# Gathering the experts' tokens as pieces: two pairs at a time, in place of gathered rows that are turned

## The chip, the cores and the metric

One Trainium2 chip, one NeuronCore. The metric is the device time of one execution in microseconds, as the median of several runs. One execution was also taken by the hardware profiler; the rows below come from it.

## What is computed

Two transformer blocks over 512 tokens of width 1024, in fp32. The change touches only the end of the second: a mixture of 32 experts (4 groups of 8). Each token picks one group and two experts in it. In short:

```python
for g in range(N_GROUPS):                       # 4 groups of 8 experts
    a = einsum('td,edf->tef', t, w_gate[sl])    # D = 1024, f = 256
    u = einsum('td,edf->tef', t, w_up[sl])
    hid = silu(a) * u * combine[:, g, :, None]  # two experts of a token are not 0
    y = y + einsum('tef,efd->td', hid, w_down[sl])
```

## The kernel before, in words

The kernel does not run every token through every expert. It ranks the tokens of each expert and gathers up to 64 of them (`SLOTS`) into slots; a round serves all 32 experts, and as many rounds are run as the fullest expert needs (`rounds`). With the inputs used here there is one round: the trace shows 16 pairs of experts.

**Ahead of the experts.** TensorE turns the normed tokens from channels to token rows, half a row into a PSUM bank at a time (line 1313); ScalarE evicts each half into `H2T` (line 1868), eight evictions, and then writes `H2_HIGH`, the rows rounded to fp32r (line 1872). VectorE writes `H2_LOW`, the rest, in two halves of four (`low_tokens`, line 2600), the second half behind its first picks. `place` (line 2624) compares the rank of each token with the slot numbers and writes `PICKS`, a matrix of 0 and 1, 64 columns for each expert.

**A pair of experts** is `expert_pair` (line 1358) on TensorE, with helpers on ScalarE and VectorE that follow by semaphores:

- gate, then up: 32 fp32 matmuls each (line 1366), the gathered tokens `XE` as weights (64 columns, two experts side by side in the array), 256 columns of expert weights moving;
- `gather` (line 1339) for the next pair: two halves of 8 fp32r matmuls each, picks as weights (128 columns: two experts), 512 columns of token rows moving. The result is token rows in slots;
- two turns of the hidden rows `MH` (line 1374), which VectorE made from Silu (ScalarE, line 1900) and the up result (line 2664);
- `turn_tokens`: ScalarE has copied each gathered half to `TOK` (line 1884); TensorE turns it in eight pieces of every eighth channel (line 1349, read with a step of 8 elements), and ScalarE copies the turned pieces to `XE` (line 1888);
- down: 16 matmuls of 512 columns (line 1387); ScalarE and VectorE copy a half of the result each (lines 1908, 2669), and ScalarE issues the store of 512 KB to `y_scratch` (line 1911).

The weights set the piece order: channel 8p + k of an expert's weights lies on partition p, so piece k of the tokens is every eighth channel from k on.

**What sets the order.** Each engine runs its own list in order. SP issues the weight loads (line 630): two gates, two ups, two downs for a pair, 1 MB each, into six slots. Pair 0 uses `EXPERT_W`, pair 1 the slots `SECOND_W`, which are used that once, every later pair `EXPERT_W` again. A load waits until TensorE has left its slot: gates for `gu_done` of the gate part, ups for `gu_done` of the up part, downs for `down_made`. For pair 3 that is

```python
sp.wait_ge(*((gu_done, 7), (gu_done, 8), (down_made, 4))[part])
```

After the round GpSimd fetches the rows of `y_scratch` by index, and VectorE mixes them.

Of the kernel before, what the change touches and what calls it, by code (L numbers as in the profile page):

```python
# [16 lines left out]
ALU = mybir.AluOpType  # L17
# [137 lines left out]
def build(nc, a, stop=99):  # L155

    with ExitStack() as ctx:
# [145 lines left out]
        PICKS = rounded("picks", offset_of["arena"] + 10240 * 4, 2, 4, 2 * SLOTS)  # L303
        TOK = area(36864, 2, 512)
        TOK_BANK = (7, 0)
        XE = area(8192, 2, 8, 2 * SLOTS)
# [12 lines left out]
        RK, RM = area(15520, 4, 32), area(15648, 4, 34)  # L319
# [64 lines left out]
        tok_copied, tok_turned = sem("tokens_copied"), sem("tokens_turned")  # L384
# [283 lines left out]
        def _(pe):  # L668
# [665 lines left out]
            def gather(value, par, hf):  # L1334

                pe.wait_ge(placed, value)
                for tt in range(4):
                    for i_, x_ in enumerate((H2_LOW, H2_HIGH)):
                        mm = pe.matmul(ps[:, hf, :], PICKS[:, par, tt, :], x_[:, tt, hf * 512:hf * 512 + 512],  # L1339
                                       start=(tt == 0 and i_ == 0), stop=(tt == 3 and i_ == 1))  # L1340
                mm.then_inc(gathered, 1)

            tok_rows = TOK.rearrange("s h c -> s (h c)").rearrange("s (p k) -> s k p", k=KT)

            def turn_tokens(value, hf):

                pe.wait_ge(tok_copied, value)
                for k in range(4):
                    mm = pe.transpose(ps[:, TOK_BANK[hf], k * P:k * P + P], tok_rows[:, hf * 4 + k, :], ident)
                mm.then_inc(tok_turned, 1)  # L1350

            for hf in range(2):
                pe.wait_ge(h2_low, 4 * hf + 4)
                gather(2, 0, hf)
            for hf in range(2):
                turn_tokens(2, hf)

            def expert_pair(pair, j, weights, full_, loaded):
                pe.wait_ge(xe_ready, pair * 2 + 2)
                for part in range(2):  # L1360
                    for k in range(KT):
                        for e in range(2):
                            if k == 0:
# [3 lines left out]
                                           XE[:, j, k, e * SLOTS:(e + 1) * SLOTS], w[:, k, :],  # L1367
                                           start=(k == 0), stop=(k == KT - 1))
                    mm.then_inc(gu_done, 1)
                gather(pair * 2 + 4, 1 - j, 0)  # L1370
                gather(pair * 2 + 4, 1 - j, 1)
# [4 lines left out]
                turn_tokens(pair * 2 + 4, 0)  # L1376
                turn_tokens(pair * 2 + 4, 1)
# [11 lines left out]
                mm.then_inc(down_made, 1)  # L1389

# [1352 lines left out]
```

## Time and profile before

| what | value |
|---|---|
| median of 3 runs | 2370.18 us (2367.09 to 2373.69) |
| profiled execution, its own time | 2371.32 us |
| its span, first to last instruction | 2369.5 us |
| TensorE matmuls, busy | 2126.9 us (90%) |
| VectorE, ScalarE, GpSimd, busy | 1117.7, 713.0, 220.8 us |
| moved by DMA | 292.99 MB, 124 GB/s over the span |

The span is what the rows' times count from. A busy TensorE is not one at its peak, since matmuls overlap; the time from one group's start to the next group's start says more. The page gives a mean DMA rate over stages that have little in common; the rate of a stage is in the windows.

### The profile page before, as it was taken

How to read it: one execution, taken by the hardware profiler on the slowest of the kernel's cores; microseconds unless marked ns; L12 is line 12 of the kernel's file. 1: busy time of each engine (PE TensorE's matmuls, PEld its weight loads, DVE VectorE, ACT ScalarE, POOL GpSimd, SP SyncE). 2: the span in 40 equal slices, each digit the busy share in tenths (PEclk: the TensorE clock that was granted, in tenths of full speed). 3: DMA queues.
4: the chain of work that ended last, by engine and by line, in shares of the span. 5: the costliest groups of instructions: out<-in, count | busy, mean ns of one | idle time of the engine just before them, and what ended most of it. 6: DMA issues, size and time to landing. Idle time of an engine off the chain costs nothing.

```text
span 2369.5 us, 41679 instructions
## 1 busy us (share of the span) xinstructions
PE 2126.9 (90%) x17962; PEld 1483.2 (63%) x17962; DVE 1117.7 (47%) x2005; ACT 713.0 (30%) x1093; POOL 220.8 (9%) x104
## 2 busy tenths in 40 slices
PE   7968787878989999988989999989899999799994
PEld 5364646464436889765668888868555687456652
DVE  4444444443756555345567774263455633511113
ACT  2322222221231222354343332252244622422221
POOL 0020202020000000000123443420000000000001
PEclk9999899999989999999999999999999999799998
DMA  8201010102547566100423332244120232579994
GB/s 259 83 10 54 4 47 11 47 12 86 158 154 235 172 193 187 54 1 27 134 71 89 101 94 84 94 103 104 34 80 17 64 97 94 226 286 401 403 408 170
DMA packets 215532, 292.99 MB, mean 124 GB/s; under 512 B 7304, under 2 KB 191536, under 8 KB 207184
## 3 DMA queue, kind: packets, MB, share of 16 engines
q1 hardware_dynamic: 210784, 274.85, 34.6%
q0 software_dynamic: 2288, 7.44, 1.5%
q10 hardware_dynamic: 2304, 8.39, 0.9%
q8 instruction: 126, 2.06, 0.4%
q14 instruction: 30, 0.25, 0.0%
HBM read 279.84 MB, written 10.81 MB: 123 GB/s over the span
## 4 chain that ended last, share of the span: by engine, by line
PE 78%; DVE 8%; DMA 5%; ACT 4%; issue 4%; SPq 1%; POOL 0%; POOLq 0%; DVEq 0%; ACTq 0%
PE ps L682 12%; PE ps L1154 10%; PE ps L995 8%; PE ps L783 6%; PE ps L963 6%; PE ps L1185 5%; PE ps L1366 4%; DMA ring<-in_w_up 3%; PE ps L1019 3%; PE ps L1213 3%; PE ps L1049 2%; PE ps L876 2%; PE ps L1065 2%; PE ps L1136 2%; PE ps L1339 2%
## 5 line engine op out<-in xcount | busy, mean ns | idle before, releaser
L682 PE MATMUL ps<-hT,ring 128*128 128x512 f32 (+1 forms) x480 | 212.7, 599 | 3.1 <-ACT hT L1439 2.4
L783 PE MATMUL ps<-arena 64*64 64x64 f32 x6144 | 137.7, 231 | 52.4 <-issue 30.1
L1942 POOL TENSOR_TENSOR w_low<-ring,w_high 128x2048 fp32r<-128x2048 f32 x22 | 101.8, 4626 | 820.4 <-ACT w_high L1683 820.4
L682 PEld LDWEIGHTS ps<-hT,ring 128*128 128x128 f32 (+1 forms) x480 | 89.8, 189 | 120.3 <-issue 117.6
L783 PEld LDWEIGHTS ps<-arena 64*64 64x64 f32 x6144 | 121.6, 142 | 66.6 <-issue 57.5
L1154 PE MATMUL ps<-h_high,w_low 128*128 128x512 f32 x352 | 140.2, 398 | 6.6 <-DVE h_low L2381 6.5
L1154 PE MATMUL ps<-h_high,w_high 128*128 128x512 f32 x352 | 140.3, 399 | 0.0
L1154 PE MATMUL ps<-h_low,w_high 128*128 128x512 f32 x352 | 138.8, 394 | 0.0
L2268 DVE CUSTOM_DVE_ANT_0 arena<-ps,arena 128x256 f32<-128x256 f32 (+3 forms) x160 | 66.9, 468 | 124.4 <-PE ps L1065 124.3
L1469 ACT ACTIVATE arena<-ps 128x512 f32<-128x512 f32 x104 | 61.3, 597 | 193.2 <-PE ps L783 193.2
L1366 PE MATMUL ps<-ring,arena 128*64 128x256 f32 x960 | 111.3, 380 | 4.2 <-DMA ring<-in_w_up 3.3
L2403 DVE TENSOR_TENSOR rstd<-arena 128x512 f32<-128x512 f32 x22 | 98.5, 4478 | 17.5 <-ACT arena L1725 17.5
L995 PE MATMUL ps<-h_high,w_low 128*128 128x512 f32 x256 | 102.6, 401 | 2.6 <-issue 2.6
L682 PE MATMUL ps<-arena,ring 128*128 128x512 f32 (+1 forms) x208 | 95.2, 613 | 8.3 <-DVE arena L2489 5.1
L1366 PEld LDWEIGHTS ps<-ring,arena 128*64 128x64 f32 x960 | 74.8, 137 | 44.1 <-issue 7.7
L995 PE MATMUL ps<-h_low,w_high 128*128 128x512 f32 x256 | 102.1, 399 | 0.0
L995 PE MATMUL ps<-h_high,w_high 128*128 128x512 f32 x256 | 101.8, 398 | 0.0
L1625 ACT ACTIVATE arena<-arena,small 128x384 f32<-128x384 f32 (+6 forms) x96 | 68.0, 708 | 111.0 <-DVE small L2276 111.0
L783 PE MATMUL ps<-const,arena 64*64 64x64 f32 x2304 | 60.1, 243 | 37.0 <-DVE arena L2144 20.3
L1935 POOL TENSOR_TENSOR arena<-arena,const 128x512 f32<-128x512 f32 x40 | 49.9, 1270 | 460.4 <-PE ps L783 460.4
L2018 DVE SCALAR_TENSOR_TENSOR arena<-arena,small 128x256 f32<-128x256 f32 x168 | 81.4, 484 | 14.8 <-DMA arena<-in_w_ada 9.1
L1720 ACT ACTIVATE arena<-ps,cols 128x512 f32<-128x512 f32 x44 | 34.2, 778 | 159.1 <-PE ps L1154 159.1
(423 smaller groups left out, 4404.5 us busy)
## 6 DMA issues: line engine op xcount, KB each, us to landing
ring<-in_w_in SPq DMA_DIRECT2D x54, 1024.0 KB, 5.3
arena<-in_w_ada SPq DMA_DIRECT2D x80, 512.0 KB, 4.0
arena<-in_w_down SPq DMA_DIRECT2D x32, 1024.0 KB, 9.2
ring<-in_w_gate SPq DMA_DIRECT2D x30, 1024.0 KB, 9.9
ring<-in_w_up SPq DMA_DIRECT2D x30, 1024.0 KB, 11.1
ring<-in_w_up SPq DMA_DIRECT2D x44, 512.0 KB, 4.7
ring<-in_w_down SPq DMA_DIRECT2D x8, 1024.0 KB, 5.1
y_scratch<-arena ACTq DMA_DIRECT2D x16, 512.0 KB, 8.0
```

The lines of the kernel that those rows point to most:

```text
L682: mm = pe.matmul(dst, w[:, k, hf * P:hf * P + width], rhs(k), start=(start and k == 0), stop=(stop and k == kts - 1))
L783: mm = pe.matmul(ps[o, bank + s, c % 4 * C:c % 4 * C + C], tmp[s][l][r, cc], eye64[r] if x is eye64 else tmp[s][x][r, cc], start=(i == 0), ...
L963: mm = pe.matmul(ps[:, bank, :], w_[:, k, hf * P:hf * P + P], x_, start=(k == 0 and i_ == 0), stop=(k == n_ - 1 and i_ == 2))
L995: mm = pe.matmul(ps[:, bank, :], w_[:, k, hf * P:hf * P + P], x_[:, k, :], start=(k == 0 and i_ == 0), stop=(k == KT - 1 and i_ == 2))
L1019: mm = pe.matmul(ps[:, hh % 4, tt * 256:tt * 256 + 256], x_[:, k, tok:tok + P], w_[:, k, :], start=(k == 0 and i_ == 0), stop=(k == KT - 1 ...
L1154: mm = pe.matmul(ps[:, (2 * (m - first) + g) % 4, :], w_[:, k, :], x_[:, k, :], start=(k == 0 and i_ == 0), stop=(k == KT - 1 and i_ == 2))
L1185: mm = pe.matmul(ps[:, hh % 4, :], w_[:, k, hf * P:hf * P + P], x_, start=(kt == 0 and i_ == 0), stop=(kt == FT - 1 and i_ == 2))
L1213: mm = pe.matmul(ps[:, o % 4, :], w_[:, k, hf * P:hf * P + P], x_[:, k, :], start=(k == 0 and i_ == 0), stop=(k == KT - 1 and i_ == 2))
L1366: mm = pe.matmul(ps[e * SLOTS:(e + 1) * SLOTS, 2 + part, 0:256], XE[:, j, k, e * SLOTS:(e + 1) * SLOTS], w[:, k, :], start=(k == 0), stop= ...
L1942: pool.tensor_tensor(W_LOW[:, slot_, :], ring[:, slot_, :], W_HIGH[:, j % 2, :].bitcast(F32), ALU.subtract).then_inc(w_low, 1)
L2018: ins = stt(ACC[:, j % 5, :], w[:, k, :], c[k], ACC[:, j % 5, :], ALU.mult, ALU.add)
L2403: tt(val, sil[:, jj % 2, :], cvt[jj % 2][1], ALU.mult).then_inc(dve_link, 1)
```

## The change

The evictions of the turned tokens write them in piece order (all of piece 0, then piece 1, and so on), so that 128 channels of a piece lie side by side. The gathering is the other way round: the token rows of one piece are the weights, and the picks of four experts (256 columns) move. Its result stands as `XE` wants it, so `TOK`, its copies and the turns are gone. A step is now two pairs (`j` = 0, 1): during one step the eight pieces of the next are gathered, 0 and 1, then 2 and 3, around the hidden rows' turns of the even pair, 4 and 5 around those of the odd one, 6 and 7 behind the odd pair's down matmuls. `XE` has two sets of four quarters (two pieces each); ScalarE copies a quarter when both its pieces stand. The gathering of the first step stands whole ahead of pair 0. Loops of TensorE and ScalarE have four pairs in a turn. The diff, with layout lines and repeats cut:

```diff
 H2_LOW = rounded("h2_low", offset_of["arena"] + 4096 * 4, 4, D)
-PICKS = rounded("picks", offset_of["arena"] + 10240 * 4, 2, 4, 2 * SLOTS)
-TOK = area(36864, 2, 512)
-TOK_BANK = (7, 0)
-XE = area(8192, 2, 8, 2 * SLOTS)
+PICKS = rounded("picks", offset_of["arena"] + 10240 * 4, 4, 4 * SLOTS)
+XE = [[area(at, 2, 4 * SLOTS) for at in (8192, 8704, 9216, 9728)], [area(at, 2, 4 * SLOTS) for at in (36864, 37376, 15872, 32768)]]
 SG, MH, MHT = area(11264, 256), area(11520, 256), area(11776, 2, 2 * SLOTS)
...
     rounds = pe.value_load(NRD[0:1, 0:1].bitcast(I32), min_val=1, max_val=T // SLOTS)
-    def gather(value, par, hf):
-        pe.wait_ge(placed, value)
+    def gather(k):
         for tt in range(4):
             for i_, x_ in enumerate((H2_LOW, H2_HIGH)):
-                mm = pe.matmul(ps[:, hf, :], PICKS[:, par, tt, :], x_[:, tt, hf * 512:hf * 512 + 512],
+                mm = pe.matmul(ps[:, k // 2 % 2, k % 2 * 256:k % 2 * 256 + 256], x_[:, tt, k * P:k * P + P], PICKS[:, tt, :],
                                start=(tt == 0 and i_ == 0), stop=(tt == 3 and i_ == 1))
-        mm.then_inc(gathered, 1)
-    tok_rows = TOK.rearrange("s h c -> s (h c)").rearrange("s (p k) -> s k p", k=KT)
-    def turn_tokens(value, hf):
-        pe.wait_ge(tok_copied, value)
-        for k in range(4):
-            mm = pe.transpose(ps[:, TOK_BANK[hf], k * P:k * P + P], tok_rows[:, hf * 4 + k, :], ident)
-        mm.then_inc(tok_turned, 1)
-    for hf in range(2):
-        pe.wait_ge(h2_low, 4 * hf + 4)
-        gather(2, 0, hf)
-    for hf in range(2):
-        turn_tokens(2, hf)
-    def expert_pair(pair, j, weights, full_, loaded):
-        pe.wait_ge(xe_ready, pair * 2 + 2)
+        if k % 2:
+            mm.then_inc(gathered, 1)
+    pe.wait_ge(h2_low, 8)
+    pe.wait_ge(placed, 4)
+    for k in range(KT):
+        if k in (4, 6):
+            pe.wait_ge(xe_ready, k // 2 - 1)
+        gather(k)
+    def expert_pair(step, j, par, pair, weights, full_, loaded):
+        if j == 0:
+            pe.wait_ge(xe_ready, step * 4 + 3)
         for part in range(2):
             for k in range(KT):
+                if j == 0 and part == 0 and k == 6:
+                    pe.wait_ge(xe_ready, step * 4 + 4)
                 for e in range(2):
...
                     mm = pe.matmul(ps[e * SLOTS:(e + 1) * SLOTS, 2 + part, 0:256],
-                                   XE[:, j, k, e * SLOTS:(e + 1) * SLOTS], w[:, k, :],
+                                   XE[par][k // 2][:, k % 2, (2 * j + e) * SLOTS:(2 * j + e + 1) * SLOTS], w[:, k, :],
                                    start=(k == 0), stop=(k == KT - 1))
             mm.then_inc(gu_done, 1)
-        gather(pair * 2 + 4, 1 - j, 0)
-        gather(pair * 2 + 4, 1 - j, 1)
+        if j == 0:
+            pe.wait_ge(placed, step * 4 + 8)
+            gather(0)
+            gather(1)
+        else:
+            pe.wait_ge(xe_ready, step * 4 + 5)
+            gather(4)
         pe.wait_ge(mhid, pair + 1)
...
         mm.then_inc(hid_turned, 1)
-        turn_tokens(pair * 2 + 4, 0)
-        turn_tokens(pair * 2 + 4, 1)
+        if j == 0:
+            gather(2)
+            gather(3)
+        else:
+            gather(5)
         pe.wait_ge(hid_ready, pair + 1)
...
         mm.then_inc(down_made, 1)
-    expert_pair(0, 0, EXPERT_W, expert_full, 16)
-    expert_pair(1, 1, SECOND_W, second_full, 16)
-    with pe.Fori(1, rounds * 8) as q:
-        for j in range(2):
-            expert_pair(q * 2 + j, j, EXPERT_W, expert_full, q * 32 + j * 16)
+        if j:
+            pe.wait_ge(xe_ready, step * 4 + 6)
+            gather(6)
+            gather(7)
+    expert_pair(0, 0, 0, 0, EXPERT_W, expert_full, 16)
+    expert_pair(0, 1, 0, 1, SECOND_W, second_full, 16)
+    for j in range(2):
+        expert_pair(1, j, 1, 2 + j, EXPERT_W, expert_full, 32 + 16 * j)
+    with pe.Fori(1, rounds * 4) as q:
+        for par in range(2):
+            for j in range(2):
+                expert_pair(q * 2 + par, j, par, q * 4 + (2 * par + j), EXPERT_W, expert_full, q * 64 + (32 * par + 16 * j))
+    pe.wait_ge(xe_ready, rounds * 32 + 4)
     for tt in range(4):
...
         act.wait_ge(h2_made, g + 1)
-        act.activation(H2T[:, g // 2, g % 2 * 512:g % 2 * 512 + 512], ps[:, 4 + g % 2, :], ACT.Copy).then_inc(h2_ready, 1)
+        act.activation(H2T[:, g // 2, :].rearrange("s (k p) -> s p k", k=KT)[:, g % 2 * 64:g % 2 * 64 + 64, :],
+                       ps[:, 4 + g % 2, :].rearrange("s (p k) -> s p k", k=KT), ACT.Copy).then_inc(h2_ready, 1)
     act.wait_ge(h2_ready, 8)
...
     ybuf = a["y_scratch"].rearrange("(e t) d -> t e d", t=2 * SLOTS)
-    def copy_tokens(value, hf):
+    def tokens(value, par, quarter):
         act.wait_ge(gathered, value)
-        act.activation(TOK[:, hf, :], ps[:, hf, :], ACT.Copy).then_inc(tok_copied, 1)
-    def tokens(value, par, hf):
-        act.wait_ge(tok_turned, value)
-        act.activation(XE[:, par, 4 * hf:4 * hf + 4].rearrange("p k s -> p (k s)"), ps[:, TOK_BANK[hf], :],
-                       ACT.Copy).then_inc(xe_ready, 1)
-    copy_tokens(1, 0)
-    copy_tokens(2, 1)
-    tokens(1, 0, 0)
-    tokens(2, 0, 1)
+        act.activation(XE[par][quarter].rearrange("p k s -> p (k s)"), ps[:, quarter % 2, :], ACT.Copy).then_inc(xe_ready, 1)
+    for quarter in range(4):
+        tokens(quarter + 1, 0, quarter)
     with act.Fori(0, rounds) as r:
-        with act.Fori(0, 8) as i:
-            for j in range(2):
-                pair = r * 16 + i * 2 + j
+        with act.Fori(0, 4) as i:
+            for par, j in ((0, 0), (0, 1), (1, 0), (1, 1)):
+                pair = r * 16 + i * 4 + (2 * par + j)
+                quarters = r * 32 + i * 8 + (4 * par + 5)
                 act.wait_ge(gu_done, pair * 2 + 3)
                 act.activation(SG, ps[:, 2, 0:256], ACT.Silu).then_inc(silu_m, 1)
-                copy_tokens(pair * 2 + 3, 0)
-                copy_tokens(pair * 2 + 4, 1)
-                tokens(pair * 2 + 3, 1 - j, 0)
-                tokens(pair * 2 + 4, 1 - j, 1)
+                tokens(quarters + 2 * j, 1 - par, 2 * j)
+                if j == 0:
+                    tokens(quarters + 1, 1 - par, 1)
                 act.wait_ge(down_made, pair + 2)
-                act.wait_ge(y_stored[j], r * 128 + i * 16 + 16)
+                act.wait_ge(y_stored[j], r * 128 + i * 32 + (16 * par + 16))
                 act.activation(YO[:, j, 0:512], ps[:, 4, :], ACT.Copy).then_inc(copied["A"], 1)
...
                 act.wait_ge(copied["D"], pair + 2)
-                act.dma_start(ybuf[:, bass.ds(i * 2 + j, 1), :].rearrange("t e d -> t (e d)"),
+                act.dma_start(ybuf[:, bass.ds(i * 4 + (2 * par + j), 1), :].rearrange("t e d -> t (e d)"),
                               YO[:, j, :]).then_inc(y_stored[j], 16)
+                if j:
+                    tokens(quarters + 3, 1 - par, 3)
         for tt in range(4):
...
     lk.done(ts(RM[:, :, 0:32], RM[:, :, 0:32], far, None, ALU.add))
-    lk.done(ts(RM[:, :, 32:34], RM[:, :, 0:2], -float(SLOTS), None, ALU.add))
+    lk.done(ts(RM[:, :, 32:36], RM[:, :, 0:4], -float(SLOTS), None, ALU.add))
     ts(SINK[:, 4:5], ZERO, 1.0, None, ALU.add).then_inc(copied["D"], 1)
...
     ts(SINK[:, 8:9], ZERO, 1.0, None, ALU.add).then_inc(gu_done, 2)
-    def place(col_, par, second):
+    def place(col_, which):
         rank_ = RM[:, :, col_:col_ + 1] if isinstance(col_, int) else RM[:, :, bass.ds(col_, 1)]
-        tt(PICKS[:, par, :, second * SLOTS:(second + 1) * SLOTS], SLOT_NO.unsqueeze(1).broadcast_to([P, 4, SLOTS]),
+        tt(PICKS[:, :, which * SLOTS:(which + 1) * SLOTS], SLOT_NO.unsqueeze(1).broadcast_to([P, 4, SLOTS]),
            rank_.broadcast_to([P, 4, SLOTS]), ALU.is_equal).then_inc(placed, 1)
-    place(0, 0, 0)
-    place(1, 0, 1)
+    for which in range(4):
+        place(which, which)
     low_tokens(1)
...
                 pair = r * 16 + i * 2 + j
-                dve.wait_ge(down_made, pair + 1)
-                for second in range(2):
-                    place(i * 4 + (2 * j + 2 + second), 1 - j, second)
+                if j == 0:
+                    dve.wait_ge(gathered, r * 32 + i * 4 + 4)
+                    for which in range(4):
+                        place(i * 4 + (4 + which), which)
                 dve.wait_ge(gu_done, pair * 2 + 4)
...
                 dve.tensor_copy(YO[:, j, 512:D], ps[:, 5, :]).then_inc(copied["D"], 1)
-        dve.wait_ge(placed, r * 32 + 34)
+        dve.wait_ge(placed, r * 32 + 36)
         ts(RM, RM, -float(SLOTS), None, ALU.add).then_inc(round_link, 1)
```

## Rows read from the trace of the kernel before

**Rows 1.** The page's slices: GB/s that the DMA engines moved, 40 slices.

```profile
GB/s 259 83 10 54 4 47 11 47 12 86 158 154 235 172 193 187 54 1 27 134 71 89 101 94 84 94 103 104 34 80 17 64 97 94 226 286 401 403 408 170
```

**Rows 2.** The chain that ended last: start us, us, engine, output, line, instructions.

```profile
912.03 11.41 PE ps L1019 x96
...
2050.90 5.30 PE ps L1339 x16
...
2058.77 7.13 PE ps L1366 x64
...
2075.22 6.91 PE ps L1366 x64
...
2082.13 3.89 PE ps L1339 x16
...
2091.43 6.91 PE ps L1366 x64
...
2107.65 6.93 PE ps L1366 x64
...
2313.86 3.67 PE ps L1366 x30
...
2323.25 3.61 PE ps L1387 x16
```

**Rows 3.** Windows: us, busy by engine, granted TensorE clock, DMA share, GB/s.

```profile
2050.90:2058.80 7.90, 6.48 (x26) 4.96 (x26) 6.74 (x13) 2.35 (x5) 0.00 (x0) 0.81 0.01 2
2107.70:2313.90 206.20, 197.10 (x1308) 125.96 (x1304) 28.39 (x63) 47.80 (x80) 0.00 (x0) 1.00 1.00 401
2125.00:2142.00 17.00, 15.22 (x100) 9.26 (x98) 1.21 (x4) 3.95 (x6) 0.00 (x0) 1.00 1.01 418
2158.70:2175.39 16.69, 15.93 (x104) 9.71 (x102) 1.91 (x5) 4.16 (x7) 0.00 (x0) 1.00 1.01 417
2192.50:2209.51 17.01, 15.56 (x102) 10.25 (x100) 1.54 (x4) 3.95 (x6) 0.00 (x0) 1.00 1.02 420
2142.50:2143.00 0.50, 0.50 (x8) 0.32 (x6) 0.50 (x2) 0.35 (x1) 0.00 (x0) 1.00 0.28 115
2146.00:2146.50 0.50, 0.50 (x8) 0.40 (x6) 0.00 (x0) 0.00 (x0) 0.00 (x0) 1.00 0.81 188
```

**Rows 4.** Timeline of SP's DMA queue around pair 5: start us, us.

```profile
2132.80 0.81 SPq L630 DMA_DIRECT2D ring<-in_w_up  x2
2142.09 0.90 SPq L630 DMA_DIRECT2D arena<-in_w_down  x2
```

**Rows 5.** Timeline ahead of the expert stage: evictions of tokens, picks, differences.

```profile
2040.27 0.60 ACT L1868 ACTIVATE arena<-ps 128x512 f32<-128x512 f32 x1 [0.72 <-PE ps L1313]
...
2042.07 0.60 ACT L1868 ACTIVATE arena<-ps 128x512 f32<-128x512 f32 x1 [0.35 <-PE ps L1313]
...
2050.01 0.75 DVE L2624 TENSOR_TENSOR picks<-arena 128x256 fp32r<-128x256 f32 x2
...
2050.68 2.49 DVE L2600 TENSOR_TENSOR h_low<-arena,h_high 128x512 fp32r<-128x512 f32 x4
```

**Rows 6.** Weight loads, one line of the kernel each: ns min/median/max, first and last start.

```profile
L1019 PEld LDWEIGHTS ps<-w_low,h_high x192: 187/188/192, 876.0 to 946.4; 128*128 128x128 f32 x192
...
L1349 PEld LDWEIGHTS ps<-const,arena x136: 185/193/207, 2056.9 to 2322.9; 128*128 128x128 f32 x136
...
L1374 PEld LDWEIGHTS ps<-const,arena x32: 138/138/139, 2069.4 to 2321.2; 128*128 128x128 f32 x32
```

**Rows 7.** Timeline inside pairs: the multiply, hidden rows' turns, a store's issue.

```profile
2082.17 0.42 DVE L2664 TENSOR_TENSOR arena<-ps,arena 128x256 f32<-128x256 f32 x1 [5.36 <-PE ps L1366]
...
2085.84 0.38 PE L1374 MATMUL ps<-const,arena 128*128 128x128 f32 x2
...
2143.20 0.34 ACTq L1911 DMA_DIRECT2D y_scratch<-arena  x1
```

More of the change, by code:

```diff
@@ L317, in build @@
         SEL, F1, F2 = [area(15136 + 128 * i_, 4, 32) for i_ in range(3)]
-        RK, RM = area(15520, 4, 32), area(15648, 4, 34)
+        RK, RM = area(15520, 4, 32), area(15648, 4, 36)
         NRD, SINK = area(15844, 4), area(15848, 12)
@@ L383, in build @@
         h2_high, h2_low = sem("h2_high_made"), sem("h2_low_made")
-        tok_copied, tok_turned = sem("tokens_copied"), sem("tokens_turned")
         logits_copied, logits_turned = sem("logits_copied"), sem("logits_turned")
```

## The prediction, made before the changed kernel ran

> **What bounds the kernel now.** I read the page's slices first, then the chain that ended last, then the windows by pair, then the queue of SP. In the slices the transfers stand at 401 to 408 GB/s in slices 37 to 39 and nowhere else [rows 1]: that is the expert stage, the one that the change touches. In the chain one pair of experts is 64 matmuls for gate and up, 16 for gathering, a stretch in which the pieces are copied and turned, and 16 for down (3.6 us), 16.21 us from one pair to the next (2075.22 to 2091.43) [rows 2]. So far it looks like TensorE's stage. The windows correct that. From 2107.7 to 2313.9 us the transfers' share is 1.00, at 401 GB/s, 82.7 MB in 206.2 us; three pairs in it ran at 418, 417 and 420 GB/s [rows 3], so others must have run well below 401. A pair moves 6.29 MB of weights and stores 0.52 MB, 6.81 MB: at 418 GB/s that is 16.3 us. So two bounds lie within 0.1 us of each other, 16.2 for TensorE and 16.3 for the queue, and the stage pays for their meeting: it averages 16.86 us (13 pairs from 2107.65 to 2326.86) [rows 2].
>
> How it pays can be seen once. The six weight slots are reloaded as TensorE leaves them: gates after the gate matmuls, up after the up matmuls, down after the down matmuls. SP issues the up loads of pair 5 at 2132.80 and the down loads of pair 5 only at 2142.09, 9.3 us later [rows 4]; in between the queue runs dry, and the window at 2142.5 moves 115 GB/s [rows 3]. Those 9.3 us are the gathering, the copying and turning, and the down matmuls.
>
> **The change, part by part.** All is set against the profiled execution, 2371.32 us for a span of 2369.5 us; that is 1.1 us over the median of 2370.18.
>
> Prologue. All eight pieces of two pairs are now gathered before pair 0. DVE places four picks instead of two, +0.75 us, so its four differences for the second half end at 2053.9 instead of 2053.2 [rows 5], and TensorE waits for all of them: it starts at 2054.0, where it started at 2050.90 [rows 2]. It then runs 64 matmuls of 256 columns. Their price is in another stage: 96 of that shape, each with its own load of 188 ns, took 11.41 us, 0.119 us each [rows 2, 6]; I take 0.12, 7.7 us. The granted clock was 0.81 over 2050.9 to 2058.8, so some 3.0 us of it were at 1.2 GHz [rows 3]; TensorE comes from as long a pause again, so I add half of that, 1.4. Pair 0 starts at 2063.1 instead of 2058.77: +4.3. The copies and turns that stood at the end of the old prologue are gone, and three of the four new copies lie under the gathering of the next piece; the fourth is first needed 12 matmuls into the gates, 1.3 us, against 0.60 for a copy of this size [rows 5].
>
> Evictions in piece order. The eight evictions of the turned tokens now write each group of 8 values 512 bytes apart. No row has such a write. Two evictions and their turns take 1.80 us (2040.27 to 2042.07) [rows 5], one eviction being 0.60. Nearest in kind is a strided read: the weight load of the old turns, from rows 32 bytes apart, took 193 ns where the turn of the hidden rows took 138 [rows 6]. With that factor, 1.4, an eviction takes 0.84; five of the eight stand in the chain (the others run beside a turn), 5 x 0.24 = 1.2 us. Bounds: nothing (ScalarE may write at any stride as fast), and doubled, 5 x 0.6 = 3.0. I take 1.2, by the row in kind. The Trainium skill, SBUF — State Buffer, section Specifications, speaks against this edit: an SBUF line holds 16 bytes, and an access pattern that hits each line once pays for every crossing. By that rule the upper half of the bounds is likelier and the sum below ends nearer -7.3 than -9.1; without it, at -10.3. The weight loads agree with the rule; for a write no row here decides.
>
> The pairs. Gate and up stay, 6.91 us; down stays, 3.6 [rows 2]. Gathering stays in columns (64 x 256 for two pairs, where it was 32 x 512), 32 x 0.12 = 3.84 us per pair. The eight turns of pieces and the waits for their copies go; the two turns of the hidden rows stay, some 0.3 [rows 7]. Each extra break between the two kinds of matmul I cost at 0.1 (an estimate: 16 gathering matmuls took 3.89 us, 32 of half the columns at 0.119 make 3.81) [rows 2]. An even pair is then 6.91 + 3.84 + 0.3 + 3.6 + 0.1 = 14.8 us, an odd one, with one break more, 14.9: 1.4 and 1.3 less. The multiply that the hidden rows wait for took 0.42 us from 2082.17, the gathering began at 2082.13 [rows 2, 7]; even the single piece (0.96 us) in front of it in an odd pair covers that, and the piece behind covers the copy of the turned rows, also 0.42 by shape. That cover is thin: if it fails, it costs some 0.3 us in odd pairs.
>
> Moved and added waits. Pieces 6 and 7 are gathered behind the odd pair's down matmuls, 1.9 us; their copy stands on ScalarE behind its half of the result and the issue of the store, which in one pair came at 2143.20, 1.1 us after the down loads' issue, and took 0.34 [rows 4, 7]. So ScalarE is free at +1.5, the piece is there at +2.0, copied at +2.7, and needed at +3.3 (1.9 plus 12 gate matmuls). Nothing, with 0.5 us in hand; behind it on ScalarE stands only the next pair's Silu, due at +5.4. The store itself is issued no later. DVE's new wait (the gathering of all pieces before four new picks) holds the picks, the multiply and two copies behind it, and TensorE would wait for the picks; they are due 9 us after the down matmuls and ready after some 4. Nothing. ScalarE drops two copies of 0.60 in each pair; it was not on the path but through the turns. SP's queue issues the same loads in the same order.
>
> The start of the train. Pairs 0 to 2 give 1.4 + 1.3 + 1.4 = 4.1 us. The down loads of pair 3, from which the queue no longer rests, are issued 4.3 + 1.2 - 4.1 = 1.4 us later than at 2107.7.
>
> The train. Between the up and down loads' issues lie now 7.9 us in an even and 6.1 in an odd pair instead of 9.3, and TensorE, at 14.8, is well under the queue's 16.3. So the queue should not run dry: the 82.7 MB at 418 GB/s take 197.8 us, and with the same 1.2 us of start 199.0 instead of 206.2: -7.2. Bounds: 0 (the dips are not from dryness), and -8.1 at 420 GB/s.
>
> The tail. From the last up loads' landing, 2313.86, to the last down matmul, 2326.86, were 13.0 us [rows 2]. Now 3.67 + 1.06 + 0.3 + 1.06 + 3.6 = 9.7; the unused pieces 6 and 7 lie under the store. -3.3.
>
> Sum: +1.4 - 7.2 - 3.3 = **-9.1 us**; profiled execution 2362.2, median 2361.1.
>
> **The rivals.**
> A. The queue hides it. If the dips come from stores that cross loads and not from a dry queue, they stay. Then +1.4 - 3.3 = -1.9: 2368.3. For it: the share, and 188 GB/s at 2146.0, when loads were queued again, 2.8 us behind a store's issue [rows 3, 7]. Against: three whole pairs with their stores at 417 to 420 [rows 3].
> B. A heavier prologue: evictions at the doubled price, or the clock low for all 64 matmuls (+6.3). The earlier queue doesn't give it back. -9.1 + 1.8 to 6.3 = -7.3 to -2.8: 2362.9 to 2367.4. Against: the clock rose within 3 us of the old start.
> C. Slower: weights bind the gathering. Half as many columns behind every load: if a load of 188 ns can't hide under 107 ns of columns, a gathering matmul takes 0.19. Prologue 64 x 0.19 = 12.2 and some 0.5 for the slow clock, so +7.9, and the evictions' +1.2; a pair 6.91 + 6.0 + 0.5 + 3.6 = 17.0: +0.8 in each of three, +0.15 in each of thirteen, -3.0 for the pieces behind the last down matmuls: +10.5, 2380.7. It decides from 0.17 us on, where a pair passes the queue's 16.3. Against: the 0.119 with equal loads [rows 2, 6].
> D. The change doesn't do what it says: the fourth copy of pieces comes late, or the thin covers fail, so that a pair is as long as before. Then +1.4 + 4.1 with no train, tail -2: about +3.5, 2373.7.
>
> **How the numbers follow.** Forecast 0.56, A 0.24, B 0.10, C 0.04, D 0.06. 0.3% is 7.1 us, about what a measurement of this kernel tells from no change. The forecast's own range, -12.6 (no strided price, no slow clock, 420 GB/s) to -5.5 (eviction doubled, three quarters of the train), 2357.6 to 2364.7, passes 7.1 in some nine of ten cases by my reading: faster 0.50 and 0.03 of B. A, the rest of the forecast and of B, and half of D are the same: 0.40. Slower: C and the half of D in which the waits cost more than the lost gain, 0.07. The range, down to 2357.5 and up to 2369.5, takes in the forecast, A and B.
>
> **What would show it.** Right: pair 0 at about 2063; pairs 1 to 3 some 14.8 us apart; from pair 4 on 16.3 us with 1.4 us of waiting for up loads in each; no window near 115 GB/s; gathering matmuls 0.12 apart. Wrong: windows after each store as low as before (A); evictions over 1 us (B); 0.19 (C); TensorE waiting for ScalarE's pieces at the seventh gate matmul pair (D).

## The result, and the profile after

Over 20 runs of each, the changed kernel has a median of 2369.38 us (2361.12 to 2375.34), the kernel before 2373.88 (2367.09 to 2380.82). The ratio is 0.9984, with a 95% interval of 0.9976 to 0.9992: by the ratio 3.8 us faster (1.9 to 5.7), 0.16%, where 9.1 us were forecast. (The forecast set its 2361.1 us against the 2370.18 of three runs; over 20 runs the kernel before lies 3.7 us higher, so the differences are what can be compared, not the times.) The profiled execution took 2365.7 us (span 2363.9) against 2371.32, 5.6 less. Of that, 0.9 us lie ahead of the change: the router's first matmul begins at 2020.18, where it began at 2021.07. So the change shows -4.7 us in the trace, and the forecast has to be held against that.

First the chain that ended last, of the changed kernel: start us, us, engine, output, line, instructions.

```profile
2055.10 10.07 PE ps L1335 x64
2065.17 7.06 PE ps L1358 x64
2072.23 2.11 PE ps L1335 x16
...
2080.06 6.91 PE ps L1358 x64
...
2094.99 7.06 PE ps L1358 x64
...
2109.87 6.93 PE ps L1358 x64
2117.25 13.85 DMA ring<-in_w_up
2131.14 3.68 PE ps L1358 x30
2135.27 11.58 DMA ring<-in_w_up
...
2306.46 9.82 DMA arena<-in_w_down
2316.41 3.67 PE ps L1387 x16
...
2342.39 3.67 PE ps L1408 x16
```

The reader is to see three things against [rows 2]. The gathering stands whole ahead of pair 0, which starts at 2065.17: 44.99 us after the router's first matmul, where it was 37.70, so +7.3 (forecast +5.5). Pairs 0 to 2 take 14.89, 14.93 and 14.88 us, as forecast. And from pair 3 on the chain no longer runs through TensorE: it goes through the loads of up weights. TensorE waits for the queue, which the wait view says directly (engine, line, awaited; us, times, longest us):

```profile
PE ps L1358 <- DMA ring<-in_w_up: 7.1, 12, 1.8
PE ps L1387 <- DMA arena<-in_w_down: 3.4, 7, 0.6
```

Then the start, as a timeline. One row with x2 or x4 holds so many instructions back to back.

```profile
2039.92 1.94 ACT L1875 ACTIVATE arena<-ps 128x512 f32<-128x512 f32 x2 [0.32 <-PE ps L1310]
2042.17 3.74 ACT L1875 ACTIVATE arena<-ps 128x512 f32<-128x512 f32 x4 [0.31 <-PE ps L1310]
...
2051.22 1.42 DVE L2628 TENSOR_TENSOR picks<-arena 128x256 fp32r<-128x256 f32 x4
2052.56 2.49 DVE L2604 TENSOR_TENSOR h_low<-arena,h_high 128x512 fp32r<-128x512 f32 x4
2055.10 0.58 PE L1335 MATMUL ps<-picks,h_low 128*128 128x256 f32 x1 [5.97 <-DVE h_low L2604]
```

Four evictions in 3.74 us are 0.94 each, where they took 0.60 [rows 5]. These last four run without a gap: there ScalarE, not the turns, sets the pace; the first four still alternate with turns. Counted from the router, the last eviction ends 1.9 us later than in the kernel before. TensorE has waited 5.97 us when the gathering begins. The windows show what it meets there (columns as in [rows 3]):

```profile
2055.10:2060.00 4.90, 4.90 (x23) 4.90 (x24) 3.74 (x9) 0.60 (x1) 0.00 (x0) 0.50 0.02 3
2060.00:2065.20 5.20, 5.20 (x45) 5.07 (x46) 2.57 (x6) 1.19 (x2) 0.00 (x0) 1.00 0.00 0
2109.90:2310.10 200.20, 190.04 (x1404) 122.29 (x1400) 27.78 (x61) 30.97 (x53) 0.00 (x0) 1.00 1.01 413
2110.00:2112.00 2.00, 2.00 (x22) 1.35 (x20) 0.69 (x1) 0.59 (x1) 0.00 (x0) 1.00 0.40 88
2117.90:2302.90 185.00, 175.10 (x1285) 113.46 (x1285) 25.97 (x58) 28.92 (x49) 0.00 (x0) 1.00 1.02 417
```

For 4.9 us the granted clock is 0.50, 1.2 GHz, and a gathering matmul comes every 0.21 us; then 2.4 GHz and every 0.12. The train of transfers takes 200.2 us instead of 206.2, at 413 GB/s instead of 401, and at 417 once its first 8 us are over. The queue's issues show why. SP, start us, us:

```profile
2116.82 0.82 SPq L627 DMA_DIRECT2D ring<-in_w_up  x2
2123.20 0.90 SPq L627 DMA_DIRECT2D arena<-in_w_down  x2
...
2134.84 0.81 SPq L627 DMA_DIRECT2D ring<-in_w_up  x2
2142.66 0.90 SPq L627 DMA_DIRECT2D arena<-in_w_down  x2
```

Up to down is 6.4 us in an odd and 7.8 in an even pair, where it was 9.3 in every pair [rows 4]. Cut into windows of 1 us, the 185 us from 8 us behind pair 3's start hold eleven below 300 GB/s in the kernel before and one in the changed kernel (ten to thirteen and none or one, as the windows are placed).

The ledger of the profiled execution: +3.1 at the start of the train (+7.3 less the 4.2 of pairs 0 to 2), -6.0 in the train, -3.0 in the tail (10.0 us where 13.0 were), and +1.2 behind the last down matmul, where nothing was forecast; -4.7 in all.

### The profile page after: what moved, and what is told of

Same layout as the page of the kernel before. It is cut to its first block, busy times and chain, and to the rows that moved or that the text cites. A ratio compares the mean times of both kernels' runs of the same rounds, so it can differ in the third digit from the quotient of the medians.

```text
span 2363.9 us, 41980 instructions
## 1 busy us (share of the span) xinstructions
PE 2122.3 (90%) x18130; PEld 1485.9 (63%) x18130; DVE 1119.3 (47%) x2007; ACT 693.6 (29%) x1057; POOL 221.3 (9%) x104
## 3 DMA queue, kind: packets, MB, share of 16 engines
q1 hardware_dynamic: 210784, 274.85, 34.5%
## 4 chain that ended last, share of the span: by engine, by line
PE 75%; DVE 8%; DMA 8%; ACT 4%; issue 4%; SPq 1%; POOL 0%; POOLq 0%; DVEq 0%; ACTq 0%
PE ps L679 12%; PE ps L1151 10%; PE ps L992 8%; PE ps L780 6%; PE ps L960 6%; DMA ring<-in_w_up 6%; PE ps L1182 5%; PE ps L1016 3%; PE ps L1210 3%; PE ps L1358 3%; PE ps L1046 2%; PE ps L873 2%; PE ps L1062 2%; PE ps L1133 2%; DVE arena L2272 2%
## 5 line engine op out<-in xcount | busy, mean ns | idle before, releaser
L780 PE MATMUL ps<-const,arena 64*64 64x64 f32 x2304 | 59.2, 241 | 38.3 <-DVE arena L2148 20.3
L1151 PEld LDWEIGHTS ps<-h_high,w_low 128*128 128x128 f32 x352 | 66.3, 188 | 26.7 <-issue 6.8
```

Of the source, the lines that this page charges most:

```text
L780: mm = pe.matmul(ps[o, bank + s, c % 4 * C:c % 4 * C + C], tmp[s][l][r, cc], eye64[r] if x is eye64 else tmp[s][x][r, cc], start=(i == 0), ...
L1151: mm = pe.matmul(ps[:, (2 * (m - first) + g) % 4, :], w_[:, k, :], x_[:, k, :], start=(k == 0 and i_ == 0), stop=(k == KT - 1 and i_ == 2))
```

## The experiments

All times below are of one profiled execution for each kernel. "Start" counts from the router's first matmul, since the stages ahead of it differ by some us from one execution to the next. The ratio is to the kernel before, from timed runs, with its 95% interval.

| kernel | first gathering matmul | gathering | pair 0 | pair 3 to last down matmul | ratio |
|---|---|---|---|---|---|
| before | +29.8 | - | +37.7 | 219.2 | 1 |
| changed | +34.9 | 10.07 | +45.0 | 210.2 | 0.9984 (0.9976 to 0.9992) |
| contiguous | +32.8 | 9.40 | +42.2 | 212.0 | 0.998 (0.9964 to 0.9996) |
| read_strided | +32.7 | 9.41 | +42.1 | 210.0 | 0.9969 (0.9953 to 0.9985) |
| early | +32.6 | 9.60 | +42.2 | 210.4 | 0.9975 (0.996 to 0.9991) |
| warm | +34.9 | 7.94 | +42.8 | 211.6 | 0.9989 (0.9974 to 1.0005) |
| all_three | +30.4 | 7.91 | +38.3 | 211.9 | 0.996 (0.9944 to 0.9976) |
| gap | +34.5 | 10.11 | +44.6 | 218.2 | 1.0037 (1.0019 to 1.0055) |
| late | +34.5 | 10.12 | +44.6 | 213.3 | 1.0003 (0.9985 to 1.0021) |
| no_stores | +34.5 | 10.11 | +44.6 | 195.6 | - |
| deep_mid | +34.9 | 9.98 | +44.9 | 206.7 | 0.9976 (0.9961 to 0.999) |
| before_deep_mid | +29.8 | - | +37.7 | 210.8 | 0.997 (0.9957 to 0.9983) |
| deep_all | +30.4 | 7.91 | +38.3 | 213.6 | 0.9948 (0.9928 to 0.9968) |

### The price of the strided eviction

contiguous:

```diff
-act.activation(H2T[:, g // 2, :].rearrange("s (k p) -> s p k", k=KT)[:, g % 2 * 64:g % 2 * 64 + 64, :],
-               ps[:, 4 + g % 2, :].rearrange("s (p k) -> s p k", k=KT), ACT.Copy).then_inc(h2_ready, 1)
+act.activation(H2T[:, g // 2, g % 2 * 512:g % 2 * 512 + 512], ps[:, 4 + g % 2, :], ACT.Copy).then_inc(h2_ready, 1)
```

> The changed kernel with the eviction of the turned tokens written as before, each half a row in one run (the piece order is left out, so the tokens of the output are mixed up; the work is the same). Theory 1, the strided write has a price and the evictions are on the path: one eviction back from about 0.94 to 0.60 us, two evictions in 1.80 us instead of 1.9, the last one ends some 1.9 us earlier, the first gathering matmul some 1.9 us earlier against the router's matmuls, and the time falls by 1.5 to 2. Rival, the gathering waits for something else (ranks, picks): evictions at 0.60, the first gathering matmul within 0.5 us of where it was, no gain.

read_strided keeps the piece order and swaps which side of the copy is strided:

```diff
-act.activation(H2T[:, g // 2, :].rearrange("s (k p) -> s p k", k=KT)[:, g % 2 * 64:g % 2 * 64 + 64, :],
-               ps[:, 4 + g % 2, :].rearrange("s (p k) -> s p k", k=KT), ACT.Copy).then_inc(h2_ready, 1)
+act.activation(H2T[:, g // 2, :].rearrange("s (k p) -> s k p", k=KT)[:, :, g % 2 * 64:g % 2 * 64 + 64],
+               ps[:, 4 + g % 2, :].rearrange("s (p k) -> s k p", k=KT), ACT.Copy).then_inc(h2_ready, 1)
```

> The changed kernel with the same piece order, made by the other side of the copy: ScalarE reads PSUM every eighth value and writes eight runs of 64 values. Theory 1, the price lies in writing SBUF 512 bytes apart: evictions at 0.60 to 0.65 us, first gathering matmul 1.5 to 1.9 us earlier, time lower by the same. Rival, it lies in any stride, or in the count of short runs: 0.85 us or more, and no gain.

The timeline of read_strided, ScalarE's evictions:

```profile
2038.82 0.60 ACT L1875 ACTIVATE arena<-ps 128x512 f32<-128x512 f32 x1 [0.26 <-PE ps L1310]
2039.77 0.60 ACT L1875 ACTIVATE arena<-ps 128x512 f32<-128x512 f32 x1 [0.35 <-PE ps L1310]
2040.62 0.60 ACT L1875 ACTIVATE arena<-ps 128x512 f32<-128x512 f32 x1 [0.26 <-PE ps L1310]
```

An eviction is back at 0.60 us, with gaps again in front of it, both without the piece order and with the order made on the reading side. The first gathering matmul comes 2.2 us earlier in both than in the changed kernel, and 1.8 earlier than in gap, late and no_stores below, whose start is the changed kernel's. So the price is in the write, 512 bytes from one value to the next; reading PSUM 32 bytes apart costs ScalarE nothing. The Trainium skill, SBUF — State Buffer, section Specifications, says that an access pattern that touches a 16-byte line only once is slowed: for this write the trace agrees, 0.94 against 0.60. Theory 1 stands, and read_strided is the same change without the price.

### The wait for all differences, and the clock

early:

```diff
-pe.wait_ge(h2_low, 8)
+pe.wait_ge(h2_low, 4)
 pe.wait_ge(placed, 4)
 for k in range(KT):
+    if k == 4:
+        pe.wait_ge(h2_low, 8)
```

> The changed kernel, but the first four pieces wait only for the first four differences, which hold them; the last four pieces wait for all eight. Theory: the first gathering matmul comes where the picks end, 2.4 us earlier (2052.6 where it was 2055.1), the 64 matmuls take the same 10 us or a little more if the clock rises a fixed time behind the start, pair 0 starts 2.0 to 2.5 us earlier and the time falls by 2. Rival, the clock rises at the same moment of the stage and not a fixed time behind the start of work: the matmuls before it cost double, pair 0 starts only 1.2 us earlier. Second rival, the last four differences are late for piece 4: a wait of over 0.3 us there.

warm:

```diff
+for i_ in range(13):
+    pe.matmul(ps[:, 2, 0:P], ident, ident, start=True, stop=True)
 pe.wait_ge(h2_ready, 8)
```

> The changed kernel with 13 matmuls of the unit matrix (128 columns, fp32, result unused) on TensorE in the pause ahead of the gathering, some 0.43 us each at 1.2 GHz, 5.6 us of a pause of 6.0. Theory, the gathering ran 4.9 us at 1.2 GHz because TensorE came out of a pause: the granted clock is 1.00 when it starts or within 1 us of it, the 64 matmuls take 7.7 to 8.3 us instead of 10.07, pair 0 and the end come about 2 us earlier. Rival, the clock follows something else: still some 5 us at 1.2 GHz and 10 us for the gathering; or the added matmuls run over and cost up to 1 us.

The timeline of early and then that of warm, TensorE around the first gathering matmul:

```profile
2051.78 0.55 PE L1335 MATMUL ps<-picks,h_low 128*128 128x256 f32 x1 [3.65 <-DVE picks L2630]
```

```profile
2057.24 5.10 PE L1328 MATMUL ps<-const 128*128 128x128 f32 x26
2063.39 0.39 PE L1338 MATMUL ps<-picks,h_low 128*128 128x256 f32 x1 [1.06 <-DVE h_low L2607]
```

In early the gathering follows the picks, 2.3 us sooner after the router, with no wait at piece 4; pair 0 starts 2.8 us sooner. In warm the gathering starts where it did, but at 2.4 GHz from its first matmul (0.23 us to the next, then 0.12), and takes 7.94 us instead of 10.07. TensorE worked through the pause and the clock rose within it: the windows of warm, columns as before.

```profile
2057.40:2061.00 3.60, 3.60 (x18) 3.60 (x18) 3.23 (x16) 1.35 (x6) 0.00 (x0) 0.50 0.00 0
2061.00:2062.00 1.00, 1.00 (x10) 1.00 (x9) 1.00 (x2) 0.00 (x0) 0.00 (x0) 0.83 0.00 0
...
2063.40:2071.30 7.90, 7.90 (x66) 7.77 (x66) 5.63 (x9) 1.79 (x3) 0.00 (x0) 1.00 0.00 0
```

So the gathering pays 2.1 us here for starting at the lower clock, and work in the pause ahead takes that away. How long the lower clock lasts from the first gathering matmul on differs: 4.9 us in the changed kernel, 3.8 in early, 3.4 in contiguous and read_strided, 3.0 in the kernel before. It does not follow the length of the pause. This is contiguous, its first gathering matmul and a window of 3.4 us from there:

```profile
2052.47 0.58 PE L1335 MATMUL ps<-picks,h_low 128*128 128x256 f32 x1 [6.44 <-DVE h_low L2603]
2052.50:2055.90 3.40, 3.40 (x16) 3.40 (x17) 2.24 (x9) 0.00 (x0) 0.00 (x0) 0.51 0.02 5
```

It had waited longer than the changed kernel, 6.44 us against 5.97, and was slow for 1.5 us less. Both ideas of early's expectation miss: the clock rose 3.8 us behind the start and not 4.9, and at +36.4 us and not at +39.8. What sets the length stays open.

By the time, none of the four single edits is told apart from the changed kernel: all their intervals overlap with its 0.9976 to 0.9992, and in warm, at 0.9989, nothing of the 2.1 us shows. What they show, they show in the traces.

all_three is read_strided, early, 8 of the warm-up matmuls, and 60 more ahead of the turns of the mixed rows:

```diff
+for i_ in range(60):
+    pe.matmul(ps[:, 6, 0:P], ident, ident, start=True, stop=True)
 for tt in range(4):
     pe.wait_ge(mixed[tt], rounds)
```

> The changed kernel with four edits: piece order by reading PSUM every eighth value, the first four pieces gathered behind the first four differences, 8 matmuls of the unit matrix in the pause ahead of the gathering, and 60 of them (some 0.21 us each) in the pause ahead of the turns of the mixed rows. If the terms measured one by one add up, counted from the router's first matmul: first gathering matmul at +30.3 (it was +34.9), the 64 of them in 7.9 to 8.6 us (10.07), pair 0 at +38.2 to +39 (+45.0), the train and the tail as they were to 1.5 us, the last 16 turns of mixed rows in 2.3 us instead of 3.67; in all 7 to 9 us less than the changed kernel and 11 to 13 less than the kernel before, a ratio of 0.995. Rival: the queue of weights takes the gain back, since pair 3's down loads are then issued earlier but the train runs at its own rate from a later moment: pair 0 early, and less than half of it left at the last down matmul.

The start comes as summed: gathering at +30.4, pair 0 at +38.3, 6.7 us sooner than in the changed kernel. The time falls less, 5.7 us by the two ratios: pair 3 to the last down matmul takes 211.9 us. The queue does not simply take an earlier start back: the five kernels with one and the same expert stage (contiguous, read_strided, early, warm, all_three) lie between 210.0 and 212.0 whatever their start, 211.2 on the mean, and the changed kernel's 210.2 was one of the short ones. With one trace of each kernel and a spread of 2 us, though, that the queue takes back up to 1 us is not ruled out. The last 16 turns of mixed rows took 2.29 us here; in deep_all, with the same 60 matmuls ahead of them, 3.30, so these do not always keep the clock up.

### The 1.2 us behind the last down matmul

The changed kernel's last turns took 3.67 us at 1.2 GHz. In the kernel before they were these, by its timeline:

```profile
2348.94 2.29 PE L1401 MATMUL ps<-const,arena 128*128 128x128 f32 x16 [0.95 <-DVE arena L2643]
```

In the variants of the changed kernel that leave this place alone the same 16 took 2.92 (contiguous), 3.67 (read_strided, early and no_stores), 2.77 (warm), 3.18 (gap), 3.68 (late) and 2.50 us (deep_mid), and 3.49 in before_deep_mid, which has none of the change. So the 1.2 us are the clock at that moment, which differs from trace to trace. That the change has no part in it is likely, but with one trace of the kernel before it is not shown.

### What empties the queue

gap and late add the same twelve unused gathering matmuls to every pair, once between the up and the down matmuls, once behind the down matmuls:

```diff
+for i_ in range(6):
+    for x_ in (H2_LOW, H2_HIGH):
+        pe.matmul(ps[:, 7, 0:256], x_[:, i_ % 4, 0:P], PICKS[:, i_ % 4, :], start=True, stop=True)
```

> The changed kernel with 12 more gathering matmuls (result unused, 0.12 us each, 1.44 us) in every pair between the up and the down matmuls, behind the pieces gathered there. A pair is 16.3 us on TensorE again, and between the issues of up and down loads lie 9.3 us in even and 8.1 in odd pairs. Theory, the dips of before come from a queue that runs dry while TensorE sits between up and down: the windows below 300 GB/s come back, the train (pair 3's start to the last up loads' landing) takes 203 to 206 us instead of 200.2. Rival, the dips of before came from the stores or from copies and turns: the train stays within 1 us of 200. In both theories pairs 0 to 2 cost 4.3 and the tail 1.4 more.

> The same 12 added matmuls, 1.44 us in every pair, but behind the down matmuls. TensorE's pair is 16.3 us as well, while the issues of up and down loads stay 7.8 and 6.6 us apart. If it is the time between up and down that empties the queue, the train stays at 200 to 201.5 us. If it is that a pair on TensorE is as long as on the queue, the train is as long as with the added matmuls between up and down, 203 to 206. Pairs 0 to 2 cost 4.3 more, the tail nothing or up to 1.4 in an even pair.

The wait view of TensorE in the train, first of gap, then of late:

```profile
PE ps L1358 <- DMA ring<-in_w_up: 3.3, 4, 1.4
PE ps L1393 <- DMA arena<-in_w_down: 1.8, 1, 1.8
```

```profile
PE ps L1358 <- DMA ring<-in_w_up: 0.9, 1, 0.9
```

and three windows of gap, the 185 us of the train and two dips:

```profile
2123.80:2308.80 185.00, 179.89 (x1367) 122.18 (x1367) 25.13 (x56) 27.81 (x47) 0.00 (x0) 1.00 0.99 401
2150.80:2151.80 1.00, 1.00 (x12) 0.69 (x10) 0.63 (x1) 0.50 (x1) 0.00 (x0) 1.00 0.53 102
...
2220.80:2221.80 1.00, 1.00 (x12) 0.69 (x10) 0.68 (x1) 0.55 (x1) 0.00 (x0) 1.00 0.23 90
```

With the matmuls in the gap, up to down is 9.3 us again in even pairs, fourteen windows of 1 us lie below 300 GB/s, the rate is back at 401, and the stretch takes 218.2 us, nearly the 219.2 of before. With the same matmuls behind the down matmuls the rate is 409, and the stretch takes 213.3, 16.7 us a pair (pair 3 starts at 2107.93, pair 15 at 2308.27) where TensorE alone needs 16.5 (pairs 0 to 2), with 0.9 us of waiting and half as many low windows, seven (six to ten as they are placed, against eleven to fifteen in gap). Against the pace of its own pairs 0 to 2, gap loses 7.7 us from pair 3 to pair 15, the kernel before 7.1, late 2.2. Equal work and equal stores, the added matmuls 5 us apart: what counts is the time between up and down, and neither copies nor turns are needed to bring the dips back. (The number given for late, 200 to 201.5 us, was set wrong: 16.5 us a pair on TensorE exceed the queue's 16.3 and hide what the queue could do. What tells is the waiting.)

no_stores leaves out the 16 stores. `y_scratch` is filled at the start of the program in their place, which puts the router's first matmul 25 us later; so only the stretch from pair 3 on is read here, and the time of its single run is not.

```diff
-act.dma_start(ybuf[:, bass.ds(i * 4 + (2 * par + j), 1), :].rearrange("t e d -> t (e d)"),
-              YO[:, j, :]).then_inc(y_stored[j], 16)
+act.activation(SINK[:, 2 + j:3 + j], ZERO, ACT.Copy).then_inc(y_stored[j], 16)
```

> The changed kernel without the 16 stores of results (a result that stands in y_scratch from the start of the program is mixed in their place; what is left out is the stores). A pair then moves 6.29 MB. If stores cost the queue only their bytes, the train goes at 413 to 418 GB/s, 15.05 to 15.2 us a pair, just over the 14.9 of TensorE: some 184 to 187 us from pair 3's start to the last up loads' landing instead of 200.2. If stores that cross loads cost more than their bytes, the rate rises to 425 GB/s or more and TensorE's 14.9 becomes the bound, 181 to 183 us.

In the chain of no_stores pair 3 and pair 15 begin here:

```profile
2134.99 6.93 PE ps L1359 x64
...
2317.36 7.25 PE ps L1359 x64
```

That is 15.2 us a pair (182.37 / 12), 6.29 MB in 15.2 us, 414 GB/s: without stores the queue moves bytes at the rate that it has with them (413 and 417), so a store costs its bytes and no more. TensorE, at 14.9, is near enough that a higher rate would show only in part; that half of the question stays open. It also shows the size of what the queue hides: with 1.25 us less to move, the pair is 1.1 us shorter.

### The same gain without the change

deep_mid gives the queue more to do: gates and ups of odd pairs stay in the second set of slots, so that they load a pair earlier.

```diff
+def gates_ups(q, quad, j, part):
+    _, w, c_ = PARTS[part]
+    sp.wait_ge(gu_done, (q * 2 + j) * 2 + part - 1)
...
+        expert_load((EXPERT_W, SECOND_W)[j][i_], w, c_, bass.ds(quad * 4 + (2 * j + e), 1), (expert_full, second_full)[j][i_])
...
+gates_ups(q, quad, j, 0)
+downs_before(q, quad, last, j)
+gates_ups(q, quad, j, 1)
```

> The changed kernel with a deeper queue of weights: gates and ups of odd pairs go on using the second set of slots, which the changed kernel uses only for pair 1, so that they can be loaded a pair earlier; the down loads of the pair ahead are issued behind the ups (pairs 4 to 7) or between gates and ups (from pair 8 on). Theory, the changed kernel is bound by the queue: TensorE needs 14.9 us a pair and waits to 16.3 because the loads of a pair begin only when the slots of the pair ahead are left, and the queue lies idle between pairs 1 and 3. Then pairs 3 to 6 or so go at 14.9, later ones at 16.3, no window below 300 GB/s in the train, and pair 3's start to the last down matmul takes 198 to 205 us instead of 210.2. Rival, 16.3 us a pair is all that TensorE and the copies allow, or the queue moves less with more loads in it: 209 us or more.

> The same deeper queue in the kernel before. If the dips of its train come from the queue running dry between up and down loads, they go and TensorE's own 16.2 us a pair is left: pair 3's start to the last down matmul takes 211 us instead of 219.2, no wait of TensorE for weights, and the kernel is about as fast as the changed one. If the dips come from stores crossing loads, they stay and it takes 216 or more.

> The changed kernel with the deeper queue and the four edits of the earlier run (piece order by reading PSUM with a stride, early start of the gathering, and the two warm-ups of TensorE). Counted from the router's first matmul, pair 0 at +38.3 as in that run (+45.0 in the changed kernel), the train as in the run with the deeper queue alone, the end 1.0 us shorter: 13 to 18 us less than the changed kernel, a ratio of 0.992 to 0.994 to the kernel before. Rival: with pair 0 earlier the queue has less time ahead of the train and takes back what the earlier start gives: as the deeper queue alone to 2 us.

The chain of before_deep_mid, pair 3 and the last:

```profile
2111.54 6.91 PE ps L1391 x64
2118.45 3.89 PE ps L1364 x16
2124.17 3.58 PE ps L1412 x16
...
2306.10 6.91 PE ps L1391 x64
...
2318.73 3.61 PE ps L1412 x16
```

No transfer stands in it. Every pair takes the 16.21 us that [rows 2] show for TensorE (2111.54 to 2306.10, twelve pairs), and pair 3 to the last down matmul is 210.8 us where it was 219.2. The load order alone takes the waits away: the kernel before, without the change, is then at 0.997 (0.9957 to 0.9983), as fast as the changed kernel by their intervals. Rival A, dips from stores that cross loads, had asked for 216 or more.

deep_mid missed its number (206.7 us against 198 to 205), deep_all missed more (213.6, and a ratio of 0.9948 where 0.992 to 0.994 was expected). Both lose where the order of the loads switches, at pair 8; the window of deep_mid, and that of deep_all:

```profile
2174.00:2178.00 4.00, 4.00 (x28) 1.76 (x26) 0.69 (x1) 0.60 (x1) 0.00 (x0) 1.00 0.31 129
```

```profile
2170.00:2174.00 4.00, 4.00 (x32) 2.09 (x30) 0.69 (x1) 0.60 (x1) 0.00 (x0) 1.00 0.21 48
```

SP stands at the down loads of pair 7, which wait for pair 6's down matmuls, with the ups behind them, and the queue runs out. deep_mid loses at the end too: the last pair's down loads are issued when the down matmuls of pair 14 are done, and TensorE's last 13 us follow with nothing else to move. At 418 GB/s the two windows alone lose 2.8 and 3.5 us of the queue's time. deep_all's rival, that the queue takes the earlier start back, fits its trace: pair 0 comes 6.6 us sooner than in deep_mid, and pair 3 to the last down matmul takes 6.9 us longer. The timed runs put it 6.6 us ahead of deep_mid all the same, with intervals that just overlap; one trace does not settle this. deep_all is still the fastest kernel here, at a median of 2356.66 us: its interval lies wholly under that of the changed kernel. That of all_three (2358.95 us) touches both, so it is told apart from neither. Another order at the switch was not tried.

## Why the prediction was wrong

The mechanism of the train was the forecast one. Four terms of the sum were too favourable, and two of them, the evictions and the clock, rest on premises that did not hold.

- **Evictions.** "With that factor, 1.4, an eviction takes 0.84; five of the eight stand in the chain", 1.2 us. An eviction took 0.94, and the first gathering matmul came 1.8 to 2.2 us later for it (contiguous and read_strided). That 0.84 came near is luck: the factor does not measure a stride. The unstrided loads of L1019 took 188 ns too [rows 6], and so did those of the turns ahead of the evictions (busy us, mean ns):

```profile
L1313 PEld LDWEIGHTS ps<-const,hT 128*128 128x128 f32 x32 | 5.0, 190 | 8.6 <-ACT arena L1868 7.5 <-issue 0.8
```

  So the sentence that the weight loads agree with the rule of the Trainium skill does not stand either. The sentence by that rule (SBUF — State Buffer, section Specifications), a sum nearer to -7.3, was still the better guide; the number beside it is the 0.94.
- **Clock.** "TensorE comes from as long a pause again, so I add half of that, 1.4" (half of 3.0 is 1.5). The pause was 5.97 us, not 3.51, and the gathering ran 4.9 us at 1.2 GHz, not 3.0: 10.07 - 7.7 = 2.4 us; warm gets 2.1 of them back. The longer pause is not shown to be the reason, since contiguous waits longer still and loses 1.7. What goes with the loss is the strided write: the gathering took 9.98 to 10.12 us in the five traces that have it and no other edit of the start, 9.40 and 9.41 in the two without. With 0.8 us more ahead of the first gathering matmul and 1.0 more in the gathering, pair 0 starts at +7.3 instead of +5.5.
- **Start of the train.** "With the same 1.2 us of start." It was 2.4: 200.2 against the 197.8 of 82.7 MB at 418 GB/s. The trace of before already held it:

```profile
2108.00:2110.00 2.00, 2.00 (x22) 1.35 (x20) 1.24 (x3) 0.44 (x1) 0.00 (x0) 1.00 0.61 121
2110.00:2112.00 2.00, 2.00 (x22) 1.29 (x18) 0.00 (x0) 0.38 (x1) 0.00 (x0) 1.00 1.05 346
2112.00:2114.00 2.00, 2.00 (x22) 1.34 (x20) 0.00 (x0) 0.00 (x0) 0.00 (x0) 1.00 0.85 315
```

  These windows of the kernel before fall short of 418 GB/s by 1.4, 0.3 and 0.5 us, 2.2 together. And with 211.2 us as the mean of the five kernels with the same expert stage, train and tail gain 8.0, not the 9.0 of this trace or the 10.5 forecast.
- **Tail.** -3.0 instead of -3.3; the last downs landed 0.35 us late.

With the mean train the sum is +3.1 - 8.0 = -4.9, and nothing for the end, inside the measured 1.9 to 5.7.

What held: pairs at 14.8 to 14.9; the gathering matmul at 0.12 with its load hidden, against rival C; no wait for pieces, picks or ScalarE, against D; and the dry queue, against A, which gap against late and before_deep_mid show from two sides. Rival B was the nearest in price: its least price, 1.8 us, came, though about half of it by evictions at 0.94 and half by the clock, and neither evictions over 1 us nor the clock low for all 64 matmuls (it was for 23). The sign "1.4 us of waiting for up loads in each" came in part: 0.6 us a pair for up loads, and 3.4 us in all for down loads, for which nothing was forecast. What the prediction did not draw from its own reading: if the queue gives 16.3 us and TensorE needs 16.2, the time above that is the queue's schedule, and taking 1.4 us from TensorE is only one way to mend it. The other way gains as much.

## What to carry to other kernels

Where two bounds lie close together, price the remedy against the nearer one: 1.4 us less on TensorE in each pair bought 0.6, because the queue stood at 16.3 and only its dry spells were to be had, and an earlier load order bought them without touching TensorE. When TensorE waits ahead of a burst, price the clock with the burst: behind pauses of 3.5 to 7.0 us the gathering here ran its first 2.9 to 5.0 us at 1.2 GHz. Look for work that fills the pause, or start on the part of the data that is there. A reordering copy has two sides, and both should be priced.

## What was not expected of the hardware

ScalarE copied 128x512 fp32 from PSUM in 0.60 us whether it read PSUM in a row or 32 bytes apart, and in 0.94 us when it wrote SBUF 512 bytes apart. TensorE's stay at 1.2 GHz once the gathering began was 2.9 to 5.0 us in the ten kernels without added matmuls ahead of it, and a longer pause did not always go with a longer stay. At the end of the kernel the same 16 turns took 2.3 to 3.7 us from one trace to another.
